# Seven-product chunks: ScalarE's first copy, and VectorE's sums and remainders, put in another order

### What is the reference?

```python
def _layer_mixers(h, pos, lp, nsa_fn, sc_prev, lru_conv_prev, lru_h0):
    (q, kv_c, kv_s, kv_w, g_nsa, b_sc, c_sc, x_sc, x_lru, y_lru, g_mix) = jnp.split(
        h @ lp['w_in'], SPLIT_POINTS, axis=-1)
...
    u_lru = (hs * jax.nn.gelu(y_lru)) @ lp['w_lru_out']
    gm = jax.nn.sigmoid(g_mix.reshape(B, T, 3, D_MODEL))
    out = (gm[:, :, 0] * u_nsa + gm[:, :, 1] * u_sc + gm[:, :, 2] * u_lru) @ lp['w_o']
```

### Which lines change?

ScalarE: the copy `p_first` comes ahead of the other work of a chunk (only the conversion of weight block 6 may stand before it), both parts of the scaled queries of chunk n - 1 are made in chunk n behind it, and the conversions of the next chunk's blocks go in the order 0, 2, 1, 4, 3, 5. The counts that wait for them follow by the table `HI`. VectorE: weight sums and remainders of the next chunk move among the combinations; in chunk 0 all of them go behind the last combination, and remainders 4 and 6 of chunks 0 and 5 to 13 are made inside the chunk itself, after its `u_neg`. The block sums of the values, four in chunks 10 and 11, become one each in chunks 10, 11, 12 and 13.

```diff
--- before.py
+++ after.py
@@ -83,6 +83,7 @@
 T_1, T_2, T_3, T_4 = 0, 1, 2, 3
 LO_POOL = {0: 1, 2: 2, 3: 3, 5: 4}
 LO_DVE = {1: 1, 4: 2, 6: 3}
+HI = {0: 1, 2: 2, 1: 3, 4: 4, 3: 5, 5: 6, 6: 7}
 N_MIX, N_Q, N_KV_ = 0, 4, 8
 SEVENS = 14
 
@@ -878,7 +879,7 @@
                 split(i, nks=(KT, WT))
 
             def factor_lo(n, q):
-                pool.wait_ge(*fac_hi(NQ * n + q + 1))
+                pool.wait_ge(*fac_hi(NQ * n + HI[q]))
                 nc.gpsimd.tensor_tensor(wsL[:, q, :, :], factor(n, q), wsH[:, q, :, :].bitcast(F32), ALU.subtract)\
                     .then_inc(fac_lo_p.sem, 1)
 
@@ -1130,14 +1131,21 @@
                     nc.scalar.activation(qT[rows, 4 * i + 2 * m + r, :], src[r * DH:(r + 1) * DH, m, :], ACT.Copy,
                                          scale=SCALE).then_inc(q_moved, 1)
 
-            for q in range(NQ - 1):
+            for q in (0, 2, 1, 4, 3, 5):
                 factor_hi(0, q)
-                if q == 4:
+                if q == 3:
                     act.dma_start(wt_raw[:, :, :], w_in[0, :, COL_G:COL_G + P].rearrange("(k p) n -> p k n", p=P))\
                         .then_inc(gcols_landed, 16)
             for n in range(SEVENS):
                 x = banks(n)
-                factor_hi(n, NQ - 1)
+                if 0 < n <= N_Q:
+                    factor_hi(n, NQ - 1)
+                act.wait_ge(*prod_done(NQ * n + 1))
+                if n:
+                    act.wait_ge(*post_done(5 * (n - 1) + 2))
+                nc.scalar.activation(p_first[:, :], x[0], ACT.Copy).then_inc(p_copied.sem, 1)
+                if n == 0 or n > N_Q:
+                    factor_hi(n, NQ - 1)
                 if n < N_Q:
                     act.wait_ge(raw_landed[1], 32 * ((C_MIX2 + 2 * n) // 2) + 32)
                     if n:
@@ -1152,11 +1160,8 @@
                     gT = rstd[0:3 * N_HEADS, :]
                     nc.scalar.activation(pair(gT), E[0:3 * N_HEADS, 2:4, 0:HALF], ACT.Tanh, scale=0.5)\
                         .then_inc(gnsa_tanh, 1)
-                act.wait_ge(*prod_done(NQ * n + 1))
-                if n:
-                    act.wait_ge(*post_done(5 * (n - 1) + 2))
-                nc.scalar.activation(p_first[:, :], x[0], ACT.Copy).then_inc(p_copied.sem, 1)
                 if N_Q < n <= N_KV_:
+                    scaled_queries(n - 1, 1)
                     scaled_queries(n - 1, 0)
                 act.wait_ge(*prod_done(NQ * n + 3))
                 if 0 < n <= N_Q:
@@ -1170,20 +1175,14 @@
                 else:
                     nc.scalar.activation(assembled(n, 0, 0), x[0], ACT.Copy).then_inc(c11_out.sem, 1)
                 if n + 1 < SEVENS:
-                    factor_hi(n + 1, 0)
-                    factor_hi(n + 1, 1)
-                    factor_hi(n + 1, 2)
-                    factor_hi(n + 1, 3)
-                    factor_hi(n + 1, 4)
-                    factor_hi(n + 1, 5)
+                    for q in (0, 2, 1, 4, 3, 5):
+                        factor_hi(n + 1, q)
                 if n < N_Q:
                     act.wait_ge(*post_done(5 * n + 4))
                     nc.scalar.activation(th[:, 1, :], th[:, 1, :], ACT.Tanh, scale=0.5).then_inc(gate_done.sem, 1)
                     act.wait_ge(*post_done(5 * n + 5))
                     nc.scalar.activation(assembled(n, 0, 1), assembled(n, 0, 1), ACT.Tanh, scale=0.5)\
                         .then_inc(gate_done.sem, 1)
-                elif n < N_KV_:
-                    scaled_queries(n, 1)
             act.sem_inc(hi_done, 2 * (C_GM0 - C_MIX2))
             hi(C_GM0 // 2, 0, seven=NQ * (SEVENS - 1) + 4)
             act.wait_ge(*prod_done(NQ * SEVENS))
@@ -1724,17 +1723,9 @@
                 ins.then_inc(fac_sum.sem, 1)
 
             def factor_lo(n, q):
-                dve.wait_ge(*fac_hi(NQ * n + q + 1))
+                dve.wait_ge(*fac_hi(NQ * n + HI[q]))
                 nc.vector.tensor_tensor(wsL[:, q, :, :], factor(n, q), wsH[:, q, :, :].bitcast(F32), ALU.subtract)\
                     .then_inc(fac_lo_v.sem, 1)
-
-            def prepare(n):
-                for k in range(3):
-                    factor_sum(n, k)
-                factor_lo(n, 1)
-                factor_sum(n, 3)
-                factor_lo(n, 4)
-                factor_lo(n, 6)
 
             def small_tile(n, m):
                 dve.wait_ge(*sm_done(2 * n + m + 1))
@@ -1763,8 +1754,6 @@
             factor_lo(0, 1)
             factor_sum(0, 3)
             mix1(3)
-            factor_lo(0, 4)
-            factor_lo(0, 6)
             for n in range(SEVENS):
                 x = banks(n)
                 more = n + 1 < SEVENS
@@ -1777,40 +1766,48 @@
                     dve.wait_ge(wt_hi, 1)
                     nc.vector.tensor_tensor(wtL[:, :, :], wt_raw[:, :, :], wtH[:, :, :].bitcast(F32), ALU.subtract)\
                         .then_inc(wt_lo, 1)
-                if more:
-                    for k in range(3):
-                        factor_sum(n + 1, k)
+                if n == 0 or n > N_Q:
+                    factor_lo(n, 4)
+                    factor_lo(n, 6)
+                if n == SEVENS - 1:
+                    block_sum(3)
+                    settle()
+                    for j in range(2):
+                        rows = slice(j * DH, (j + 1) * DH)
+                        o = 2 * NBLK + j * NBLK
+                        nc.vector.tensor_copy(kc_pad[rows, :, o:o + NBLK], kc_sum[rows, 0:2, :]).then_inc(cmp_sums, 1)
+                if more and n:
+                    factor_sum(n + 1, 0)
+                    factor_sum(n + 1, 1)
                 dve.wait_ge(*prod_done(NQ * n + 4))
                 nc.vector.tensor_tensor(u_pos[:, :], x[1], p_first[:, :], ALU.subtract).then_inc(post_done.sem, 1)
-                if more:
-                    factor_lo(n + 1, 1)
                 dve.wait_ge(*prod_done(NQ * n + 5))
                 dve.wait_ge(*post_done(5 * n + 2))
                 if N_Q + 2 <= n < N_KV_:
                     dve.wait_ge(q_moved, 4 * (n - N_Q - 1))
                 nc.vector.tensor_tensor(assembled(n, 1, 1), x[2], u_pos[:, :], ALU.add).then_inc(post_done.sem, 1)
-                if more:
+                if more and n:
+                    factor_sum(n + 1, 2)
+                    factor_lo(n + 1, 1)
+                    if n >= N_Q:
+                        factor_sum(n + 1, 3)
+                dve.wait_ge(*prod_done(NQ * n + 6))
+                nc.vector.tensor_tensor(assembled(n, 1, 0), x[3], u_pos[:, :], ALU.add).then_inc(post_done.sem, 1)
+                dve.wait_ge(*prod_done(NQ * n + 7))
+                nc.vector.tensor_tensor(assembled(n, 0, 1), u_neg[:, :], x[2], ALU.subtract).then_inc(post_done.sem, 1)
+                if n == 0:
+                    for k in range(3):
+                        factor_sum(1, k)
+                    factor_lo(1, 1)
+                if n < N_Q:
                     factor_sum(n + 1, 3)
                     factor_lo(n + 1, 4)
-                if n in (N_KV_ + 2, N_KV_ + 3):
-                    block_sum(2 * (n - N_KV_ - 2))
-                dve.wait_ge(*prod_done(NQ * n + 6))
-                nc.vector.tensor_tensor(assembled(n, 1, 0), x[3], u_pos[:, :], ALU.add).then_inc(post_done.sem, 1)
-                if n in (N_KV_ + 2, N_KV_ + 3):
-                    block_sum(2 * (n - N_KV_ - 2) + 1)
-                dve.wait_ge(*prod_done(NQ * n + 7))
-                nc.vector.tensor_tensor(assembled(n, 0, 1), u_neg[:, :], x[2], ALU.subtract).then_inc(post_done.sem, 1)
-                if more:
                     factor_lo(n + 1, 6)
-                if n < N_Q:
                     for m in range(2):
                         small_tile(n, m)
+                if N_KV_ + 2 <= n < SEVENS - 1:
+                    block_sum(n - N_KV_ - 2)
                 if n == N_KV_ + 4:
-                    settle()
-                    for j in range(2):
-                        rows = slice(j * DH, (j + 1) * DH)
-                        o = 2 * NBLK + j * NBLK
-                        nc.vector.tensor_copy(kc_pad[rows, :, o:o + NBLK], kc_sum[rows, 0:2, :]).then_inc(cmp_sums, 1)
                     dve.wait_ge(*c11_out(n + 1))
                     dve.wait_ge(*post_done(5 * n + 5))
                     for m in range(2):
```

### What does the profiler show before the change?

The page is one execution under the profiler, slowest core; times in us unless marked ns, Lnnn a source line. Parts: engine busy times, 40 slices in busy tenths (PEclk is TensorE's granted clock), DMA queues, the critical chain, the costliest instruction groups (busy, mean ns, idle before and its releaser), DMA issues.

```text
span 1155.1 us, 20609 instructions
## 1 busy us (share of the span) xinstructions
PE 1109.9 (96%) x8360; PEld 1022.6 (89%) x8360; DVE 571.6 (49%) x785; ACT 413.8 (36%) x609; POOL 478.3 (41%) x289
## 2 busy tenths in 40 slices
PE   6999999889989999999999999999999999999997
PEld 5998999889989888955554699999999999999997
DVE  6867546677767840556772744453332333201132
ACT  5215243234454434245545322433332323221221
POOL 5342545345444532326721134343434343434540
PEclk9999999899999999999999999999999999999999
DMA  7426222414333332463127682323232323233221
GB/s 232 155 75 216 85 74 66 122 60 129 97 125 85 98 113 83 124 220 66 37 49 228 184 295 77 107 74 110 74 108 74 107 75 106 75 98 101 71 76 75
DMA packets 109573, 127.87 MB, mean 111 GB/s; under 512 B 10542, under 2 KB 102854, under 8 KB 107967
## 3 DMA queue, kind: packets, MB, share of 16 engines
q1 hardware_dynamic: 105608, 120.19, 33.7%
q10 hardware_dynamic: 3895, 6.70, 1.8%
HBM read 111.90 MB, written 16.17 MB: 111 GB/s over the span
## 4 chain that ended last, share of the span: by engine, by line
PE 56%; DVE 3%; DMA 3%; issue 1%; POOL 1%; ACT 1%; DVEq 0%
PE D L2234 38%; PE E L2234 5%; PE D L2551 4%; PE D L2536 1%; PE D L2537 1%; DMA th<-keep_th 1%; DMA rows_b<-rnorm_d 1%; PE E L2513 1%; DVE nmax L1904 1%; PE E L2614 1%; PE E L2668 1%; POOL slot L911 1%; PE E L2479 1%; DMA k<-k 1%; DVE obuf L1928 1%
## 5 line engine op out<-in xcount | busy, mean ns | idle before, releaser
L872 POOL TENSOR_TENSOR w_lo<-w_raw,w_hi 128x1024 fp32r<-128x1024 f32 (+1 forms) x128 | 311.8, 2459 | 434.0 <-ACT w_hi L995 413.3
L995 ACT ACTIVATE w_hi<-w_raw 128x1024 fp32r<-128x1024 f32 (+1 forms) x128 | 124.7, 1023 | 176.5 <-PE D L2234 125.3
L2234 PE MATMUL D<-onH,w_hi 128*128 128x260 f32 x800 | 161.2, 283 | 0.2 <-DVE tmp L2112 0.2
L2234 PE MATMUL D<-onH,w_lo 128*128 128x260 f32 x800 | 161.2, 283 | 0.0
L2234 PE MATMUL D<-onL,w_hi 128*128 128x260 f32 x800 | 161.0, 283 | 0.0
L2234 PE MATMUL D<-hH,w_hi 128*128 128x260 f32 x704 | 148.3, 292 | 0.0
L2234 PE MATMUL D<-hH,w_lo 128*128 128x260 f32 x704 | 142.2, 284 | 0.0
L2234 PE MATMUL D<-hL,w_hi 128*128 128x260 f32 x704 | 142.0, 283 | 0.0
L2234 PEld LDWEIGHTS D<-onH,w_hi 128*128 128x128 f32 x800 | 123.4, 188 | 0.4 <-DVE tmp L2112 0.4
L2234 PEld LDWEIGHTS D<-onH,w_lo 128*128 128x128 f32 x800 | 123.3, 188 | 0.0
L2234 PEld LDWEIGHTS D<-onL,w_hi 128*128 128x128 f32 x800 | 123.0, 188 | 0.0
(11 more groups left out here) (455 smaller groups left out, 2286.2 us busy)
## 6 DMA issues: line engine op xcount, KB each, us to landing
w_raw<-in_w_in SPq DMA_DIRECT2D x64, 512.0 KB, 4.9
w_raw<-in_w_ffn_in SPq DMA_DIRECT2D x44, 512.0 KB, 4.4
slot<-in_cache_kv SPq DMA_DIRECT2D x64, 128.0 KB, 2.5
w_raw<-in_w_ffn_out SPq DMA_DIRECT2D x16, 512.0 KB, 4.4
rows_b<-rnorm_d SPq DMA_DIRECT2D x8, 512.0 KB, 4.9
w_raw<-in_w_nsa_out SPq DMA_DIRECT2D x8, 512.0 KB, 7.5
win<-in_cache_win SPq DMA_DIRECT2D x4, 1024.0 KB, 9.3
w_raw<-in_w_o SPq DMA_DIRECT2D x8, 512.0 KB, 4.0
```

The costliest lines, as they stand in the source:

```text
L872: nc.gpsimd.tensor_tensor(wl[b][:, x], raw[b][:, x], wh[b][:, x].bitcast(F32), ALU.subtract)\
L995: nc.scalar.activation(wh[b][:, x], raw[b][:, x], ACT.Copy).then_inc(hi_done, 1)
L2234: ins = mm(out2[:, a, 0:HALF], lhsT, rhs[:, a * HALF:(a + 1) * HALF], start=first, stop=last)
```

### How fast was the old version?

| | |
|---|---|
| median of 3 runs (lowest to highest) | 1156.21 us (1155.26 to 1163.31) |
| profiled execution: time, span | 1156.8 us, 1155.1 us |
| TensorE matmul busy | 1109.9 us (96%) |
| VectorE busy | 571.6 us (49%) |
| ScalarE busy | 413.8 us (36%) |
| GpSimd busy | 478.3 us (41%) |
| TensorE's mean granted clock | 0.989 |

### What was predicted before the run?

TensorE was taken to bound the stage of seven-product chunks, with gaps only where it waits for another engine. The terms -18.9 + 2 + 4 + 2 - 6 gave about -17 us: 1140 us, between 1133 and 1149.

### Faster or slower?

Faster: a run takes 1.4% less time than it did.

| | before | after |
|---|---|---|
| median (lowest to highest) | 1156.37 us (1155.26 to 1163.31), 4 runs | 1141.55 us (1141.24 to 1143.22), 4 runs |
| span of the profiled execution | 1155.1 us | 1139.5 us |
| first and last `hi` matmul of the 14 chunks start | 215.5, 414.2 us | 216.1, 397.9 us |

The ratio over the runs is 0.9862, with a 95% interval from 0.9823 to 0.9902: 1.4% faster. The medians alone are 14.8 us apart, 1.3%. The 14 chunks take 16.9 us less from first to last (198.7 against 181.8 us), of which some 15.6 us are left in the span.

What follows compares the result with a forecast made beforehand.

Steps and rivals of the forecast that it cites:

- 18.9 us of waits gone: Stage of seven-product chunks: TensorE's waits, 8.5 us for `th`, 4.4 and 2.9 for `p_first`, 3.1 for `u_neg`, counted as gains.
- 2 + 4 us of them back: Chunk 1: 2 us until its weights are landed, converted and reduced; 4 us for `th`, there at 247, wanted at 243.
- 2 us of allowance: Later chunks: 2 us allowed because VectorE is denser there.
- 6 us of clock regained: TensorE in the stage: shorter gaps give back about 6 us of slow clock, net.
- what chunk 0 is worth: Chunk 0: the longest single wait, 5.5 us behind VectorE's sums for chunk 1, goes; part comes back in chunk 1.
- where it comes back: Chunk 1: two sums for chunk 2 stay ahead of `u_pos`; load near 245, `th` at 247, 4 us more.
- the copy at the head: ScalarE: the first product's copy precedes conversions and scaled queries, so the 7.3 us of waits for `p_first` should vanish.
- The stages behind kept the gain: Later stages should keep the gain of about 17 us, as TensorE is nearly gapless there.
- The strongest way to slower: Chunks 5 to 13: remainders and sums ahead of `u_pos` cost 4 us each, 36 us, about 1173 us; slower: chance 0.03.

### Why the time came out as predicted, and the steps that missed

The time was forecast at 1140 us (1133 to 1149) and measured at 1141.55 us, from 1156.37 us. The total held; three of the steps to it did not. Single parts of the change were timed beside the kernel before, which took 1157.9 us there; they are compared by their ratios to it.

**Main cause.** The gain is VectorE's order in chunks 1 to 13, the block sums' new place included. With that part alone, chunk 0 and all of ScalarE's program as before, the kernel took 1142.16 us (ratio 0.9872; the whole change 0.9862). Before, all of the preparation of the next chunk's weights but its last remainder stood ahead of or between the combinations of this one, and much of it ran while GpSimd was making its own remainders. In chunk 5 VectorE's timeline was (start us, us, engine, line, operation, [idle before <-releaser]):

```profile
316.35 1.70 DVE L1722 SCALAR_TENSOR_TENSOR w_raw<-w_raw,sum_b 128x512 f32<-128x512 f32 x1 [0.92 <-POOL wsL L882]
317.96 1.78 DVE L1728 TENSOR_TENSOR wsL<-sum_a,wsH 128x512 fp32r<-128x512 f32 x1
319.67 0.42 DVE L1798 TENSOR_TENSOR tmp<-D,u_pos 128x260 f32<-128x260 f32 x1
```

and GpSimd's beside it:

```profile
313.24 5.96 POOL L882 TENSOR_TENSOR wsL<-w_raw,wsH 128x512 fp32r<-128x512 f32 x4 [6.13 <-ACT wsH L1122]
```

The combination (L1798) sat behind a sum, which had itself waited 0.92 us for GpSimd, and remainder 4, 3.5 us of work. Now remainders 4 and 6 of chunks 5 to 13 are made in the chunk that uses them, right after `u_neg`, when GpSimd is idle; they take 0.68 us each (chunk 5 of the changed kernel; the last line is GpSimd's next work, after 3.56 us of idle):

```profile
304.99 0.43 DVE L1764 TENSOR_TENSOR u_neg<-p_first,D 128x260 f32<-128x260 f32 x1 [2.37 <-PE D L2396]
305.33 0.68 DVE L1727 TENSOR_TENSOR wsL<-sum_a,wsH 128x512 fp32r<-128x512 f32 x1
305.93 0.68 DVE L1727 TENSOR_TENSOR wsL<-w_raw,wsH 128x512 fp32r<-128x512 f32 x1
...
307.92 2.54 POOL L883 TENSOR_TENSOR wsL<-w_raw,wsH 128x512 fp32r<-128x512 f32 x2 [3.56 <-ACT wsH L1123]
```

How much of the gain is due to the order of the queue, and how much to operations that GpSimd no longer stretches, no run separates.

VectorE's busy time over the 14 chunks fell from 144.8 us (193 operations) to 133.3 us (195 operations, as two sums of chunk 0 now fall into the stage). TensorE's waits in chunks 2 to 13 fell from 10.4 us (2.9 for the combination before product 6, 4.7 for ScalarE's copy of product 0, 2.8 for `u_neg`, VectorE's combination before product 3) to none. The two late slow-clock stretches, 320 to 340 and 380 to 400 us, went with them: there 122 and 130 matmuls ran before, 170 and 169 after. At the full rate of 8.5 matmuls per us the lost 48 and 39 are 5.6 and 4.6 us, of which 3.6 and 2.6 us were idle, so I estimate the clock at about 4 us there. 10.4 + 4 is most of the 16.9 us by which the stage became shorter; chunks 0 and 1 together made under 2 us.

**The sum, and its luck.** The forecast was 18.9 us of waits gone, 2 + 4 us of them back, 2 us of allowance, and 6 us of clock regained. Measured, the waits fell from 19.7 us (the forecast left out 0.8 us for `u_neg` in the other accumulator banks) to 8.3 us, 11.4 us less; the other 5.5 us of the stage's 16.9 us are what the clock and all else gave back. That the total fits so well is partly luck: 8.3 us of waits came in place of 6, and the allowance of 2 us was not spent; the two misses cancel.

**Step that missed: what chunk 0 is worth.** The prediction counted the 5.5 us wait at product 6 of chunk 0 among the gains and returned 6 us for chunk 1, with 6 us of clock on top. The waits that returned were 8.3 us, all in chunk 1 (4.5, 2.0, 1.2 and 0.6 us), against 9.2 us in chunk 0 before. With chunk 0's new order alone the kernel took 1157.39 us against 1157.9 us, ratio 0.9997. What rules there is a loop through the one weight buffer of these chunks: weights land, sums and remainder 6 are made, the next load starts. Chunk 2's weights could be used at 248.98 us before, 247.72 us after, 248.44 us with chunk 0's order alone and 248.92 us with the small tiles ahead: whatever TensorE gains in chunk 0, it waits for that. The prediction had the loop, but put the landing near 245 us, from a last remainder at 239 us. It had read 242.5 us as the moment at which the buffer was free, but the remainder started then and ended at 243.18 us; its 5.8 us run from there. In the changed kernel remainders 4 and 6 took 1.78 us each with GpSimd at work, the last ended at 241.34 us, and the next sum ran 6.4 us later.

**Step that missed: where it comes back.** A wait of 4 us was forecast for product 6, behind `u_pos`. It came at product 3, for `u_neg`, 4.5 us, since chunk 0's small tiles stood ahead of it until 245.35 us. The forecast one was hidden right behind: with the small tiles moved ahead `u_neg` started 2.6 us earlier, and product 6 then waited 4.6 us. The place was wrong; that the size at product 3 agrees with the forecast is luck, as another queue made it.

**Step that missed: the copy at the head.** The 7.3 us of waits for the copy of product 0 were to vanish because it now precedes conversions and scaled queries. The 4.7 us of them in chunks 5 to 7 vanish also when it is put back, and 2.5 us stay in chunks 0 and 1: 1139.91 us, ratio 0.9843, no slower than the whole change. In chunks 5 to 7 the copy was late because the scaled queries ahead of it waited 3.00 us for VectorE's combinations; with VectorE on time that wait is 0.39 us. Moving the copy alone does remove these waits too, so either remedy serves there, but that kernel took 1155.03 us (ratio 0.9981, 0.9962 to 1.0000): the waits for `u_neg` in chunks 0, 11 and 12 grew from 3.7 to 8.5 us.

**What held.** `u_neg` comes in time when the block sums are not ahead of it: with them put back among the combinations of chunks 10 and 11 the kernel took 1146.05 us (ratio 0.9902, 0.9881 to 0.9922, against 0.9862), and TensorE waited 1.7 us for `u_neg` and 2.4 us for the combination before product 6 in chunks 11 and 12. Chunk 1 cannot start before its weights are landed and reduced: forecast 2 us, measured 2.0 us. The stages behind kept the gain (16.9 us in the stage, 15.6 us in the span). The strongest way to slower, sums and remainders delaying `u_pos` by 4 us a chunk, did not come: in chunk 5 `u_pos` started at 307.86 us the combination after it still waited 0.97 us for TensorE, and no product of chunks 5 to 13 waited.

### What carries over to other kernels?

When engines run fixed programs, ask of each wait not which instruction ends it but which queue that instruction stood in, and behind what: a late copy on ScalarE was VectorE's lateness handed on. Order each engine's work by deadline, and put operations that two engines slow each other in where the other engine rests. A long wait that ends at a load through a single buffer is not won by clearing the queue ahead of it; find the loop (land, use, free, load) first, since until it turns faster the wait only moves.

### What did the runs show of the hardware?

- A VectorE operation on two 128x512 operands in SBUF took 0.68 to 0.69 us with GpSimd idle and 1.7 to 1.8 us where GpSimd was making remainders from SBUF; with one operand from PSUM there was no slowing (the combination took 0.43 us at 309.25 us, in the middle of a GpSimd stretch of 2.54 us that began at 307.92 us). In "SBUF — State Buffer", section "SBUF: two separate sides", the Trainium skill says why: the two engines share a port pair, an "exclusive lock", "not a bandwidth split", which a VectorE operation with two SBUF inputs and a GpSimd operation that reads SBUF hold in turn. The trace agrees: 0.68 us became 1.7 to 1.8 us with two operands from SBUF, 0.43 us stayed 0.43 us with one. Timing such operations by the other engine's pauses went with 11.5 us less of VectorE's busy time over the 14 chunks.
- TensorE's clock fell after short waits. Before the change, the second of two waits of 1.8 us, which ended at 322.5 and 334.6 us, was followed by a granted clock of 0.50 from 336 to 338 us, where 11 matmuls ran in 2 us; from 340 to 342 us it was 1.00, with 19. After a single wait of 1.84 us that ended at 385.64 us it was 0.50 from 387 to 389 us. Behind the waits of 0.8 to 1.1 us in chunks 2 to 5 the granted clock stayed at 1.00 (260 to 320 us). After the change, the wait of 4.5 us in chunk 1 was followed by about 5 us at half rate (one matmul per 0.217 us instead of 0.12 us, from 245.9 to 251.0 us). A granted clock of 0.50 is the lower of its two levels (1.2 and 2.4 GHz). From 320 to 340 us the two waits cost 3.6 us, and the slow clock behind them 2 us more: a short wait is dearer than it looks.
